# One streaming-encoder step with two attention branches: ScalarE's place for a pending pass A unit in the order of events

### What is the reference?

```python
def diff_block(qp, q):
    s = jnp.einsum('bqhmd,bkhmd->bhmqk', q.astype(f32), kd) * SCALE
    bias = table[t5_bucket(kpos[None, :] - qp[:, None])]
    s = s + jnp.transpose(bias, (2, 0, 1))[None, :, None]
    mask = (kpos[None, :] // CHUNK) <= (qp[:, None] // CHUNK)
    s = jnp.where(mask, s, NEG_INF)
    p = jax.nn.softmax(s, axis=-1)
    a = p[:, :, 0] - lam * p[:, :, 1]
    return jnp.einsum('bhqk,bkhe->bqhe', a, vd)
```

### What does the change do?

Ahead of the scores and exponentials of every pass B unit, X of the last pass A unit is put into the list, if that unit is of a diff block, is not the last of its block, and has not been taken yet. It is then left out behind the next pass A unit. Only ScalarE has work for X, and only for diff blocks. Where several pass A units fall to one pass B unit, X between them stays where it was.

```diff
         out, finish = [], []
+        summed = set()
...
                 out.append(("A", done))
-                if done > a_first[b]:
+                if done > a_first[b] and done - 1 not in summed:
                     out.append(("X", done - 1))
...
             if u == b_first[b] and b % BLOCKS == 1 and 2 <= f + 1 < FT:
                 out += [("L", f + 1, 0), ("L", f + 1, 1)]
+            if done and is_diff(A_UNITS[done - 1][0]) and done - 1 not in summed and done - 1 != a_last[A_UNITS[done - 1][0]]:
+                out.append(("X", done - 1))
+                summed.add(done - 1)
             out += [("B", u), ("E", u)]
```

### What does the profiler show before the change?

One profiled execution on the slowest core, in us unless ns is written; L12 is line 12 of the kernel. 1 busy time (PEld: TensorE's weight loads), 2 busy tenths in 40 slices (PEclk: granted clock), 3 DMA queues, 4 the chain that ended last, 5 costly groups with the idle time before them and its releaser, 6 DMA issues.

```text
span 2603.2 us, 35097 instructions
## 1 busy us (share of the span) xinstructions
PE 2478.4 (95%) x13569; PEld 1977.2 (76%) x13569; DVE 1374.3 (53%) x2227; ACT 942.9 (36%) x1869; POOL 386.0 (15%) x398
## 2 busy tenths in 40 slices
PE   7999999999999999999988899899899989999998
PEld 5788888789999999999855565565565556888897
DVE  5311123315443333542368888788788786655553
ACT  4123331112222222111136645654664666322221
POOL 0100001121100000112352113103212242000000
PEclk9999999999999999999989999999999999999999
DMA  5688888958987666888560523235054023544432
GB/s 153 161 223 207 202 210 206 209 138 243 244 237 226 207 215 181 233 206 175 145 158 9 126 50 89 55 77 130 5 131 107 28 83 108 181 133 130 143 118 89
DMA packets 583892, 388.65 MB, mean 149 GB/s; under 512 B 318672, under 2 KB 538776, under 8 KB 577416
## 3 DMA queue, kind: packets, MB, share of 16 engines
q1 hardware_dynamic: 574592, 367.80, 53.8%
q0 software_dynamic: 9136, 18.63, 2.1%
HBM read 284.83 MB, written 134.79 MB: 161 GB/s over the span
## 4 chain that ended last, share of the span: by engine, by line
PE 75%; DVE 6%; SPq 5%; ACT 5%; issue 4%; DMA 3%; POOL 1%; DVEq 0%; ACTq 0%; POOLq 0%
PE p_acc L876 13%; PE p_acc L881 12%; PE p_acc L880 12%; PE a_op L2111 5%; PE a_sb L2086 4%; PE a_sb L2087 3%; PE a_op L2108 3%; PE a_sa L2064 2%; PE a_sa L2067 2%; PE e_U L1428 2%; PE e_U L1430 2%; PE e_U L1429 2%; ACT a_e L1924 2%; DVE a_nmax L1955 2%; PE a_sa L2065 2%
## 5 line engine op out<-in xcount | busy, mean ns | idle before, releaser
L876 PE MATMUL p_acc<-p_h_hi,p_w_hi 128*128 128x384 f32 (+1 forms) x1960 | 716.1, 365 | 11.9 <-DVE p_ev L586 5.5
L881 PE MATMUL p_acc<-p_h_hi,p_w_lo 128*128 128x384 f32 (+1 forms) x1920 | 688.0, 358 | 0.0
L880 PE MATMUL p_acc<-p_h_lo,p_w_hi 128*128 128x384 f32 (+1 forms) x1920 | 687.8, 358 | 0.0
L1955 DVE TENSOR_REDUCE a_nmax<-a_sa 128x1 f32<-128x1024 f32 (+7 forms) x384 | 347.2, 911 | 125.0 <-PE a_sa L2069 45.1
L1924 ACT ACTIVATE a_e<-a_sb 128x512 f32<-128x512 f32 (+3 forms) x640 | 310.4, 533 | 278.5 <-PE a_sb L2087 183.8
L876 PEld LDWEIGHTS p_acc<-p_h_hi,p_w_hi 128*128 128x128 f32 x1960 | 370.8, 189 | 52.7 <-issue 12.8
L881 PEld LDWEIGHTS p_acc<-p_h_hi,p_w_lo 128*128 128x128 f32 x1920 | 362.1, 189 | 30.4
L880 PEld LDWEIGHTS p_acc<-p_h_lo,p_w_hi 128*128 128x128 f32 x1920 | 362.6, 189 | 29.0
L692 DVE TENSOR_TENSOR p_w_lo<-p_raw,p_w_hi 128x1024 fp32r<-128x1024 f32 x96 | 125.6, 1308 | 368.8 <-ACT p_w_hi L619 368.7
L2086 PE MATMUL a_sb<-a_q,a_k 128*128 128x512 f32 (+2 forms) x640 | 276.5, 436 | 20.6 <-ACT a_e L1924 18.1
L2087 PE MATMUL a_sb<-a_q,a_k 68*128 68x512 f32 (+2 forms) x640 | 237.1, 374 | 0.0
(11 more groups left out here) (233 smaller groups left out, 3475.6 us busy)
## 6 DMA issues: line engine op xcount, KB each, us to landing
p_raw<-in_w_in SPq DMA_DIRECT2D x98, 512.0 KB, 5.7
s_k_raw<-scratch_kS SPq DMA_DIRECT2D x64, 512.0 KB, 6.9
scratch_kS<-in_cache_fox_k SPq DMA_DIRECT2D x32, 512.0 KB, 6.6
scratch_kS<-in_cache_diff_k SPq DMA_DIRECT2D x32, 512.0 KB, 6.4
s_v_raw<-in_cache_fox_v SPq DMA_DIRECT2D x8, 2048.0 KB, 11.0
s_v_raw<-in_cache_diff_v SPq DMA_DIRECT2D x8, 2048.0 KB, 10.0
a_q<-scratch_q_hi SPq DMA_DIRECT2D x32, 512.0 KB, 13.3
a_k<-scratch_k_hi SPq DMA_DIRECT2D x32, 512.0 KB, 15.2
```

The source lines that it names most:

```text
L876: nc.tensor.matmul(acc[a % 2][:, 0:n], hi, h_hi[p][:, k, at:at + n], start=(k == 0), stop=False)
L880: nc.tensor.matmul(acc[a % 2][:, 0:n], hi, h_lo[p][:, k, at:at + n], start=False, stop=False)
L881: last = nc.tensor.matmul(acc[a % 2][:, 0:n], lo, h_hi[p][:, k, at:at + n], start=False, stop=(k == DK - 1))
L1955: nc.vector.tensor_reduce(nmax[:, b % 2, c, col:col + 1], scores_of(ev[1]), axes, ALU.max, negate=True).then_inc(a_maxed, 1)
```

### How long did it take before?

| what | value |
|---|---|
| median of 3 runs | 2604.85 us (2604.55 to 2612.88) |
| the profiled execution, its own time | 2605.0 us |
| its span in the profile | 2603.2 us |
| PE busy | 2478.4 us (95%) |
| DVE busy | 1374.3 us (53%) |
| ACT busy | 942.9 us (36%) |
| POOL busy | 386.0 us (15%) |
| chain that ended last | PE 75%, DVE 6%, SPq 5%, ACT 5%, issue 4%, DMA 3% |
| X on ACT (L1891) | 192 in 162.3 us, mean 846 ns |
| E on ACT (L1924) | 640 in 310.4 us, mean 533 ns |

### What happened to the run time?

Slower: a run takes 0.68% more time than it did.

| | before | after |
|---|---|---|
| median of 4 runs | 2608.31 us (2604.55 to 2612.88) | 2626.68 us (2624.46 to 2630.42) |
| ratio after / before | | 1.0068, 95% interval 1.0048 to 1.0089 |
| profiled execution, its own time | 2605.0 us | 2630.42 us |
| its span | 2603.2 us | 2628.6 us |
| PE busy | 2478.4 us | 2491.4 us |

The change makes the kernel 18.4 us slower. The span less PE's busy time is 124.8 us before and 137.2 us after, so 12.4 us of the 25.4 are idle time of TensorE and 13.0 us are matmuls that took longer; there are 13569 of them in both. The mean granted clocks fit this. TensorE's clock has two levels, 1.2 and 2.4 GHz, and means of 0.984 and 0.979 put about 83 us of the span before and 110 us of the span after at 1.2 GHz.

The account below looks back on a forecast made before the run. The prediction took TensorE to set the pace where X runs, but not alone, with VectorE and ScalarE also busy. It summed 28 us gained less 13 us lost to 15 us gained: 2590 us, range 2573 to 2608 us.

Parts of the forecast that it names:

- That X frees the buffer too late, with ScalarE idle before it: TensorE's wait for a pass A buffer, 41.2 us: X run in ScalarE's idle time removes some 28 us of it.
- That exponentials start late behind an X that isn't ready: Where one wide pass A unit falls to each pass B unit, exponentials start up to 1.5 us later.
- 13 us back: TensorE's wait for the pass B exponentials, 18.1 us before, grows; this loses 13 us of the 28 us gained.
- the stretch that was read to price the gain: Place near 1652 us where TensorE idles 1.13 us until X ends; moved X would free the buffer about 1.1 us earlier.
- That VectorE would be the next limit: In the stretch where X runs, VectorE is busy 80% and becomes the next limit, part of the 13 us lost.
- The other side: Late exponentials stall TensorE 1 us in over half of some 80 pass B units: near 2622 us; slower by over 0.3%: 0.16.
- 45 us lost against 28 gained: The sum for the opposite outcome: stalls from late exponentials against the shorter pass A buffer wait, ending near 2622 us.

### Why was the prediction wrong?

The main cause of the 18.4 us: 100 of the 136 moved X (X is ScalarE's exponential of a pass A unit in place, with its sum) are followed by at most one pass A unit before the next pass B scores. There ScalarE, which takes its queue in order, stands idle until VectorE has the row maximum that X needs, and exponentials that were ready start late. TensorE's wait for them rose from 18.1 to 54.9 us, and its clock fell with the new gaps. With these 100 alone moved the kernel took 2648.89 us against 2605.07 us before, 43.8 us more; with only those moved that are followed by two pass A units (the other 36, and 4 of the 100 one pass B unit later) it took 2577.68 us, 27.4 us less.

Point by point:

- **That X frees the buffer too late, with ScalarE idle before it.** This was right. With the change TensorE's wait for a pass A buffer fell by 31.4 us, from 41.2 to 9.8 us; the prediction had 28 us.
- **That exponentials start late behind an X that isn't ready.** The mechanism was named, with a delay of up to 1.5 us; its own terms (1.22 and 1.31 us less 0.95 us for the next pass B scores) give 1.58 us. In one case read from the traces, exponentials that started 0.15 us behind the start of the maximum start 2.36 us behind it with the change, and TensorE idles 2.09 us. They wait for the maximum (1.22 us) and for X (about 1.1 us). VectorE also adds a bias first and began the maximum 0.37 us behind the end of its pass A scores, and the first exponential needs only the first half of the pass B scores, which was there 0.47 us behind that end and not 0.95 us. So it started 2.26 us behind its scores (1867.37 against 1865.11).
- **The term "13 us back". This step failed.** The wait for the exponentials grew by 36.8 us, almost three times as much, in 65 waits where there were 29. The prediction itself spoke of 80 or so pass B units beside single wide pass A units, but its 13 us were not worked out from a count of places and a price for each. By the list's rule, target(u), 36 of the 136 moved X have two pass A units behind them, as in the stretch that was read to price the gain, and 100 have one or none.
- **What had no term at all: TensorE's clock.** PE was busy 13.0 us longer for the same 13569 matmuls, with the mean granted clock at 0.979 against 0.984. That is half of the 25.4 us between the two profiled executions; the rest is the waits: 36.8 less 31.4 us for E (the exponentials) and X, 5.9 us for the row constants, which also had no term (it is as long in the kernel that was 27.4 us faster), and 1.7 us for a transfer. With the 13.0 us this comes within 1 us of the total. So the waits for X and E nearly cancel in total, and the kernel is slower all the same.
- **That VectorE would be the next limit.** This was right in part. VectorE's busy time stayed (1374.3 and 1372.9 us), but X waits at the head of ScalarE's queue for VectorE's maximum. With the maximum cut to 64 columns the kernel with the change took 2567.10 us and the one without it 2589.85 us, so the same change is then worth 22.8 us. With X cut to 64 columns instead, it still cost 8.0 us (2579.06 against 2571.11 us). A short maximum also relieves VectorE (1249.8 us busy with the change), so how much is the length of one reduction and how much VectorE's other load stays open.
- **The other side.** The prediction's rival, late exponentials at over half of the pass B units beside single wide pass A units for 2622 us, is what happened (2626.68 us), and it was given too small a chance. Its 45 us lost against 28 gained come near the right sum partly by luck: the two waits together cost 5.4 us (36.8 less 31.4) and not 17, and the rest was longer matmuls (13.0 us) and the wait for the row constants (5.9 us), for which the rival had no term.

The Trainium skill, page "TensorE: Matmul & The Clock Gate", section "Architectural detail: the array is 16× 32×32, not 1× 128×128", states that the queues of ScalarE and VectorE are strictly first in, first out. The trace agrees: ScalarE idled 1.41 us with X at the head of its queue, and for 1.16 us of this the first scores for the exponentials behind X were ready.

What was not isolated is why the clock fell. By and large it is lower where TensorE has more gaps (the last section), but no run changed the clock and left the gaps. It also varies between runs of one and the same kernel: seven runs of the kernel before took 2600.89 us at a mean granted clock of 0.986 to 2608.41 us at 0.982.

### What carries over to other kernels?

On an engine that works in order, moving an operation forward also moves its wait forward, and everything behind it inherits that wait, as ScalarE's wait for the maximum did here, which rose from 50.7 to 156.3 us. Before moving it, compare when its input is ready with when the work that it passes is ready, and do so for each pattern of the schedule with its count, not for the one stretch that shows the idle time. Here the same move was worth 27.4 us at the 40 places followed by two pass A units and cost 43.8 us at the 100 followed by one or none, so a condition on the place decided between gain and loss.

### What did the runs show of the hardware?

With more idle time of TensorE, its matmuls took longer too, so small gaps cost more than their own length. By profile (span less PE busy is TensorE's idle time; the changed order is that of the kernel after, the old one that of the kernel before, and short means cut to 64 columns):

| kernel | idle us | PE busy us | mean granted clock |
|---|---|---|---|
| changed order, short maximum | 101.7 | 2462.0 | 0.988 |
| old order, short X | 105.2 | 2463.0 | 0.988 |
| only X with two pass A units behind | 106.6 | 2471.4 | 0.987 |
| changed order, short X | 115.0 | 2466.5 | 0.988 |
| old order, short maximum | 117.0 | 2472.1 | 0.984 |
| before | 124.8 | 2478.4 | 0.984 |
| the change | 137.2 | 2491.4 | 0.979 |
| only X with one pass A unit or none behind | 150.3 | 2495.2 | 0.976 |

The same 13569 matmuls took up to 33 us more in all, and with one exception in order of the idle time. In the last block of the third fox tile (1833.19 to 1887.61 us before), the granted clock was 1.00 with TensorE idle for 4.4 us of 49.2 when only X with two pass A units behind were moved, 0.94 with 7.8 us of 54.4 before, 0.87 with 8.8 us of 59.1 with the change, and 0.83 with 11.3 us of 65.1 when only the others were moved.

The gaps were short. With the change, TensorE's clock fell to 1.2 GHz four times in this block, each time within 1 us of the end of a gap of 1.38, 2.09, 1.76 or 2.73 us. Not every such gap was followed by a fall: in the kernel before, none came behind one of 1.55 us in this block. That the gaps lowered the clock is what the rows suggest, and no run shows it by itself. The Trainium skill, page "TensorE: Matmul & The Clock Gate", section "What's actually happening", says that the clock gate goes by how busy TensorE has recently been, between 1.2 and 2.4 GHz; these windows agree.
